# Second and third norm of an encoder layer: row blocks transposed by DMA in place of TensorE, with three row buffers in place of two

### What is the reference?

```python
x = x + 0.5 * swiglu(rmsnorm(x, g_ff1), w_ff1_in, w_ff1_out)     # D_FF = 5632
h = rmsnorm(x, g_mix)                                            # second norm
proj = h @ w_in                                                  # 11264 columns
# proj -> window attention, Hyena convolution, memory attention, three gates -> merged
x = x + merged @ w_out
x = x + 0.5 * swiglu(rmsnorm(x, g_ff2), w_ff2_in, w_ff2_out)     # third norm inside
x = rmsnorm(x, g_post)
```

### What was edited?

In the second and third norm the 16 tiles of a block are transposed by 16 DMA issues from SyncE, each from the normed row's buffer to the destination tile, 32 KB each, with no PSUM bank and no copy. The destination is tracked in 16 parts per block instead of two. Each of the two stages has three row buffers instead of two. The other norms keep TensorE.

```diff
--- before.py
+++ after.py
@@ -320,10 +320,10 @@
     pass
 
 def TK(x, tb):
-    return [x.R((tb * 4 + i, h)) for i in range(4) for h in range(2)]
+    return [x.R((tb * 4 + i, k)) for i in range(4) for k in range(16)]
 
 def T1(x, t):
-    return [x.R((t, h)) for h in range(2)]
+    return [x.R((t, k)) for k in range(16)]
 
 def chunked(ap2d):
     return ap2d.rearrange("(k p) n -> p k n", p=128)
@@ -417,6 +417,12 @@
 
 def norm_scale_T(K, C, row, row_r, gb, xb, sm, dst, dst_r, t, banks, lane=None):
     K.stt(xb.t[:], row, sm.t[:, 2:3], gb.t[:], ALU.mult, ALU.mult, r=list(row_r) + [sm.R(), gb.R()], w=[xb.R()], lane=lane)
+    if banks is None:
+        for k in range(16):
+            o = dst[:, k, t * 128:(t + 1) * 128]
+            K.P.add("sp", lambda e, o=o, k=k: e.dma_start(out=o, in_=xb.t[:, k * 128:(k + 1) * 128], transpose=True), r=[xb.R()], w=[dst_r[k]], dma=True,
+                    cost=370.0, nbytes=32768, lane="xt")
+        return
     for h in range(2):
         b = banks[h]
         pv = K.bankb(b).rearrange("p (k c) -> p k c", c=128)
@@ -424,9 +430,9 @@
             K.tr(pv[:, k, :], xb.t[:, (h * 8 + k) * 128:(h * 8 + k + 1) * 128], C.identb.t[:], r=[xb.R(), C.identb.R()], w=K.B(b), lane="x")
         o = dst[:, h * 8:(h + 1) * 8, t * 128:(t + 1) * 128]
         if h == 0:
-            K.acopy(o, pv, r=[], w=K.B(b) + [dst_r[0]], lane=lane)
+            K.acopy(o, pv, r=[], w=K.B(b) + dst_r[:8], lane=lane)
         else:
-            K.vcopy(o, pv, r=[], w=K.B(b) + [dst_r[1]], lane=lane)
+            K.vcopy(o, pv, r=[], w=K.B(b) + dst_r[8:], lane=lane)
 
 def load_grow(K, gb, g_row):
     K.load(gb.t[:], g_row, w=[gb.R()])
@@ -536,7 +542,7 @@
             for nb in range(4):
                 K.load(w2r[nb].t[:], chunked(w_out[j0 * 128:(j0 + 12) * 128, nb * 512:(nb + 1) * 512]), w=[w2r[nb].R()], q="pool", lane="ml2")
     A.free(slots, sg, xnT)
-    rows = [A.at("m_row", (128 + 8 * i) * KB, [128, D], F32) for i in range(2)]
+    rows = [A.at("m_row", o, [128, D], F32) for o in (128 * KB, 152 * KB, 136 * KB)]
     gb = A.at("m_gb", 144 * KB, [128, D], F32)
     xb = [A.at("m_xb", o, [128, D], BF16) for o in (160 * KB, G0 + 60 * KB)]
     g_row = norm[0] if norm is not None else final[0]
@@ -547,7 +553,7 @@
     else:
         ot = [A.at("m_ot", X0 + 8 * i * KB, [128, D], F32) for i in range(2)]
     for t in range(16):
-        row = rows[t % 2]
+        row = rows[t % 3]
         K.load(row.t[:], xs[t * 128:(t + 1) * 128, :], r=[K.DR(xkey, t, nb) for nb in range(4)], w=[row.R()])
         for nb in range(4):
             for k in range(12):
@@ -558,7 +564,7 @@
         norm_rows(K, C, row.t[:], [row.R()], b, sm, lane="x")
         if norm is not None:
             K.store(xs[t * 128:(t + 1) * 128, :], row.t[:], r=[row.R()], w=[K.DR(xkey, t, nb) for nb in range(4)])
-            norm_scale_T(K, C, row.t[:], [row.R()], gb, b, sm, hT.t, T1(hT, t), t, (4, 5), lane="x")
+            norm_scale_T(K, C, row.t[:], [row.R()], gb, b, sm, hT.t, T1(hT, t), t, None, lane="x")
         else:
             o = ot[t % 2]
             K.stt(o.t[:], row.t[:], sm.t[:, 2:3], gb.t[:], ALU.mult, ALU.mult, r=[row.R(), sm.R(), gb.R()], w=[o.R()], lane="x")
@@ -1147,12 +1153,12 @@
         K.tt("dve", x.t[:], K.bank(b), x.t[:], ALU.add, r=[], w=K.B(b) + [x.R()])
         K.store(xs[t * 128:(t + 1) * 128, 0:512], x.t[:], r=[x.R()], w=[rr])
     A.free(xr, w0)
-    rows = [A.at("r_row", (178 + 8 * i) * KB, [128, D], F32) for i in range(2)]
+    rows = [A.at("r_row", o * KB, [128, D], F32) for o in (178, 186, 56)]
     gb = A.at("r_gb", 194 * KB, [128, D], F32)
     xb = [A.at("r_xb", (48 + 4 * i) * KB, [128, D], BF16) for i in range(2)]
     load_grow(K, gb, g_row)
     for t in range(16):
-        row = rows[t % 2]
+        row = rows[t % 3]
         dr = [K.DR("xs", t, nb) for nb in range(4)]
         K.load(row.t[:], xs[t * 128:(t + 1) * 128, :], r=dr, w=[row.R()])
         for i in range(3):
@@ -1164,7 +1170,7 @@
         sm = C.sm[t % 4]
         norm_rows(K, C, row.t[:], [row.R()], xb[t % 2], sm, lane="x")
         K.store(xs[t * 128:(t + 1) * 128, :], row.t[:], r=[row.R()], w=dr)
-        norm_scale_T(K, C, row.t[:], [row.R()], gb, xb[t % 2], sm, mg.t, T1(mg, t), t, (4, 5), lane="x")
+        norm_scale_T(K, C, row.t[:], [row.R()], gb, xb[t % 2], sm, mg.t, T1(mg, t), t, None, lane="x")
     A.free(rows, gb, xb, w1)
 
 NCOL = 88
```

### What did one profiled run look like?

One profiled execution on the slowest core, in us unless ns is written; L12 is line 12 of the kernel. 1 busy time (PEld: TensorE's weight loads), 2 busy tenths in 40 slices (PEclk: granted clock), 3 DMA queues, 4 the chain that ended last, 5 costly groups with the idle time before them and its releaser, 6 DMA issues.

```text
span 6110.4 us, 79535 instructions; the slowest of 8 cores (6020.7 to 6110.4 us)
## 1 busy us (share of the span) xinstructions
PE 5831.1 (95%) x29196; PEld 2802.1 (46%) x29196; DVE 2104.4 (34%) x2903; ACT 1011.0 (17%) x1587; POOL 438.1 (7%) x448
## 2 busy tenths in 40 slices
PE   5999999999999999999999997889999999999999
PEld 2444444444444444744444443334444444444444
DVE  5333333321111356264767665324101210111014
ACT  3111001111000146343121121002100000000011
POOL 1000000000000000130111110000000000000000
PEclk9999999999999999999999998999999999999999
DMA  6555787564883353455677775696233753259316
GB/s 157 103 108 118 164 212 140 118 114 75 179 126 36 118 167 73 100 162 141 167 182 182 178 194 149 141 205 214 29 42 50 183 99 42 42 140 179 47 47 195
DMA packets 606969, 782.03 MB, mean 128 GB/s; under 512 B 60920, under 2 KB 407160, under 8 KB 585724
## 3 DMA queue, kind: packets, MB, share of 16 engines
q1 hardware_dynamic: 253468, 573.12, 31.3%
q0 software_dynamic: 353120, 203.83, 26.6%
HBM read 765.69 MB, written 214.96 MB: 160 GB/s over the span
## 4 chain that ended last, share of the span: by engine, by line
PE 84%; DMA 10%; DVE 3%; issue 1%; ACT 0%; SPq 0%; POOL 0%; DVEq 0%; ACTq 0%; POOLq 0%
PE psum L360 83%; DMA xs_scr<-m_xr_v 2%; DMA p_wb_v<-w_br_a 2%; DMA g_dec_v<-c_dec 1%; DMA q_sg_v<-sb_scr 1%; DMA g_mt_v<-c_fwd 1%; PE psum L363 1%; DVE d_t_v L386 1%; DMA k_scr<-g_ko_v 1%; DMA m_row_v<-xs_scr 0%; DVE n_xb_v L389 0%; DVE d_u_v L386 0%; DMA m_xr_v<-x 0%; DMA w_sl_v<-w_in 0%; DMA xs_scr<-m_row_v 0%
## 5 line engine op out<-in xcount | busy, mean ns | idle before, releaser
L360 PE MATMUL psum<-xnT_v,m_w_v 128*128 128x512 bf16 x5632 | 1269.0, 383 | 1.5 <-DVE m_xr_v L389 1.5
L360 PE MATMUL psum<-hT_v,w_sl_v 128*128 128x512 bf16 x5248 | 1227.9, 382 | 19.8 <-DMA w_sl_v<-w_in 17.9
L360 PE MATMUL psum<-mg_v,m_w_v 128*128 128x512 bf16 x5632 | 1216.4, 379 | 0.0
L360 PE MATMUL psum<-m_w_v,m_gT_v 128*128 128x512 bf16 x4096 | 899.5, 381 | 6.2 <-DVE m_xr_v L389 6.2
L360 PEld LDWEIGHTS psum<-mg_v,m_w_v 128*128 128x128 bf16 x5632 | 551.0, 98 | 664.0
L360 PEld LDWEIGHTS psum<-xnT_v,m_w_v 128*128 128x128 bf16 x5632 | 547.5, 99 | 648.4 <-issue 40.8
L386 DVE TENSOR_TENSOR m_gT_v<-psum,m_sg_v 128x512 bf16<-128x512 f32 x352 | 243.3, 691 | 1738.9 <-PE psum L360 1738.7
L360 PEld LDWEIGHTS psum<-hT_v,w_sl_v 128*128 128x128 bf16 x5248 | 516.6, 99 | 622.7 <-issue 43.1
L378 ACT ACTIVATE m_sg_v<-psum 128x512 f32<-128x512 f32 x352 | 210.5, 598 | 2573.9 <-PE psum L360 2567.0
L360 PEld LDWEIGHTS psum<-m_w_v,m_gT_v 128*128 128x128 bf16 x4096 | 400.0, 98 | 485.5 <-issue 17.8
L389 DVE SCALAR_TENSOR_TENSOR m_xr_v<-psum,m_xr_v 128x512 f32<-128x512 f32 x256 | 176.7, 691 | 622.4 <-PE psum L360 370.1
(11 more groups left out here) (156 smaller groups left out, 3751.3 us busy)
## 6 DMA issues: line engine op xcount, KB each, us to landing
m_w_v<-w_ff_in POOLq DMA_DIRECT2D x84, 1024.0 KB, 17.4
xs_scr<-m_xr_v SPq DMA_DIRECT2D x256, 256.0 KB, 5.3
g_mt_v<-c_fwd SPq DMA_DIRECT2D x192, 256.0 KB, 4.1
m_xr_v<-xs_scr SPq DMA_DIRECT2D x192, 256.0 KB, 5.1
w_sl_v<-w_in POOLq DMA_DIRECT2D x44, 1024.0 KB, 15.2
m_w_v<-w_ff_out POOLq DMA_DIRECT2D x16, 2048.0 KB, 23.0
m_row_v<-xs_scr SPq DMA_DIRECT2D x32, 1024.0 KB, 9.0
k_scr<-g_ko_v SPq DMA_DIRECT2D x48, 512.0 KB, 4.7
```

What stands on the lines that cost most here:

```text
L360: self.P.add("pe", lambda e: e.matmul(out, lhsT=lhsT, rhs=rhs, start=start, stop=stop), r=r, w=w, cost=c, lane=lane or self.lane)
```

### What were the times without the change?

| | us |
|---|---|
| median of 3 timed runs (lowest to highest) | 6124.31 (6116.59 to 6411.3) |
| profiled execution, its own time | 6111.87 |
| span of its slowest core | 6110.4 |
| TensorE matmul busy in that span | 5831.1 (95%) |
| VectorE, ScalarE, GpSimd busy | 2104.4, 1011.0, 438.1 |
| DMA queue of SyncE, share of 16 DMA engines | 31.3% |

### What did the forecast say?

The prediction took TensorE to set the pace in both changed stages, with DMA engines becoming tighter. It set an 80 us loss in place of a 28 us gain, with 6,095 us if transfers hide, and predicted 6,200 us, range 6,090 to 6,460.

### Did it help?

The edit cost 5.4% of the run time.

The change makes the kernel slower: it took 6423.76 and 6484.57 us, a ratio to the kernel before of 1.0545 with a 95% interval of 1.033 to 1.0761.

A forecast was written before the change was run, and what follows sets the result against it.

The forecast's parts named there:

- TensorE leads and the transposes on it cost 0.89 us per block: In both changed stages TensorE sets the pace; 16 transposes between long matmul runs take 0.89 us of it per block.
- the 28 us: Forecast gain in the two changed stages: 0.89 us taken from TensorE in each of 32 blocks.
- 18 issues need 5.8 us of SyncE per block, which fits: SyncE's queue: 16 transposes, a load and a store at about 0.32 us each need 5.8 us per block.
- the DMA engines would be the tight place, up to 8.3 us more per block: Engines behind SyncE's queue: 2,048 packets per block at 65 ns, 14.6 to 16 us in all against 10.4 us of matmuls.
- The 80 us of the sum: Forecast loss in the changed stages from loaded DMA engines: about 2.5 us on each of 32 blocks.
- the sentence on a clear loss: SyncE's transposes pass singly at over a microsecond, some 21 us per block, near 6,440 us; slower by over 2%: 0.45.
- its 2.5 us per block: Half the DMA engines' excess over 10.4 us of matmuls per block, halved because shares may count overlapping transfers twice.
- the 6,095 us of full hiding: Forecast kernel time if the new transfers in the two changed stages hide entirely: about 6,095 us.
- More transfers as such: Rival in the plain-copy test: 512 more DMA transfers, or new order and waits, cost; ratio still over 1.03; no chance given.
- Mixing transposes with the row's load and store in one queue: Rival when ScalarE issues row transfers: loads queued behind transposes starve TensorE; 6,090 to 6,150 us expected; no chance given.
- A price for having any transposes there: Rival in the half-tiles test: a per-block price for mixing, whatever the number; ratio over 1.025; no chance given.

### Why was the prediction wrong?

**The main cause.** Each DMA transpose instruction holds SyncE's queue for 1.19 us, whether it moves one tile of 32 KB or two, and 16 per block of 128 rows make that queue the slowest part of two stages that TensorE had led. In the changed kernel 16 transposes, a load and a store took SyncE 22.4 us per block, and TensorE needs 10.4 us. In a run of that kernel with the load and the store issued from ScalarE instead, the time stayed at 6454.87 us. With two tiles per instruction, and so half the instructions for the same bytes, the kernel took 6109.65 us, where the changed one took 6423.76 and 6484.57 and the kernel before, on the chip of that run, 6064.27 to 6124.38.

**The sum, as it came out.** From the first transpose to the last the second norm's stage grew from 171.7 to 359.3 us and the third's from 171.2 to 364.5 us, together 381 us. At the end of the third some 60 us were hidden: TensorE ran on without a break from 4588.8 us, while transposes were issued until 4649.3. That leaves about 320 us, and the profiled spans of the slowest cores differ by 312 us (6110.4 to 6422.2).

**That TensorE leads and the transposes on it cost 0.89 us per block: right.** They are gone from it, but the 28 us could not show, since TensorE was no longer last. With two tiles per instruction 28 us were taken from TensorE, and it idled for 43 us more in these two stages than before (23.4 and 29.0 us after 3.1 and 6.3), while its matmuls there took 11 us longer (338.8 and 232.6 us after 334.8 and 225.5): some 26 us more in all.

**That 18 issues need 5.8 us of SyncE per block, which fits: wrong, and this is the step that failed.** It took the 0.32 us for which a row load holds SyncE as the price of a transpose. The median transpose held the queue for 1.19 us, with 1.28 us from one start to the next in a run, and longer ones after the load: 21 us for 16, and 22.4 us with the load and the store. A plain issue isn't one price either: as copies from one place on the chip to another the same transfers held SyncE for 0.55 us each, 8.8 us for 16. That kernel took 6194.99 us; there a second wait was the larger part of the chain (58.1% in the second norm), that for the row load, since an issue waits until the one eight before it on its queue has landed.

**That the DMA engines would be the tight place, up to 8.3 us more per block: wrong by a factor of about three.** In 14 us with the packets of 11 transposes and nothing else the engines were 13.8% busy: 14 x 0.138 / 11 = 0.18 us per transpose, 2.8 us for 16. The count of packets was near (2,048 per block forecast, 2,560 measured); their price was not, 18 ns in this window (14 us x 16 engines x 0.138 over 1,760 packets) where 65 ns had been estimated from larger ones. In both stages their share fell, from 0.56 and 0.68 to 0.46 and 0.45. The 80 us of the sum were for engines that would finish last; with 2.8 us more per block they did not, and the real cost, about four times those 80 us, stood only in the sentence on a clear loss. The sum also counted its 2.5 us per block from the 10.4 us of a block without transposes, so that they add to the 6,095 us of full hiding and give 6,175, not 6,200; this alters no step.

**The way named for a clear loss, transposes one after another at over a microsecond each, some 21 us per block and 6,440 us: this is what happened,** with 22.5 us per block and 6424 to 6485 us. It had a chance of 0.45 (slower by over 2%), a time within 2% had 0.53. The range's upper end of 6,460 us, which lies between the two measured times, goes with this sentence and not with the sum. The Trainium skill, "VectorE: DVE Perf Modes", section "The three transpose paths", gives 1,309 ns for this transpose. The trace agrees with that as a pace, 1.28 us from start to start; one transpose took 2.3 us to land.

**The rivals.** More transfers as such: in small part at most, as plain copies they left the kernel at 6194.99 us, 71 to 131 us above the one before, not over 300, and part of that is the wait for the row load. Mixing transposes with the row's load and store in one queue: no, with load and store issued from ScalarE the kernel took 6454.87 us. A price for having any transposes there: no, with 8 of 16 tiles back on TensorE the loss was 0.9% (0.2 to 1.7%). The third row buffer and the finer tracking were in all four kernels, also in the one at 6109.65 us, so they are not the cause of the loss; what they do by themselves wasn't tried. Why one instruction holds the queue for 1.19 us isn't shown either, only that a second tile adds 14 ns to it.

### What carries over to other kernels?

Price work that moves to a DMA queue by the time that each instruction holds the issuing engine, with the form of that instruction: the time of another form isn't a stand-in, and neither is the load of the DMA engines, which here fell while the queue was full. Sixteen instructions of 1.19 us against 10.4 us of matmuls decide the case before any byte is counted. If the price is per instruction, put more tiles into one: here two per instruction took back nearly all of a loss of over 300 us. That fits the Trainium skill, "DMA: Bandwidth & Descriptors", section "Rules for kernel authors", which asks to coalesce small transfers; in this case it was the issue, not the transfer, that gained (8 issues of 1.20 us per block after 16 of 1.19, while the queue moved the same 590 MB). By what TensorE still idled and how long its matmuls took, some 26 us were left, less than the 60 us by which the runs of the kernel before differ. Then look again for what waits in the same queue: with plain copies it was the eighth issue behind a row load.

### What was not expected of the hardware?

- A transpose of 128 by 256 holds the issuing queue for 1.20 us, one of 128 by 128 for 1.19 us.
- A plain copy of 32 KB within the chip's memory holds it for 0.55 us, a row load of 1 MB from HBM for 0.32 us.
- TensorE's clock fell with the waits: 0.74 and 0.81 granted over the two stretches where it had 1.00 before. One block in the timeline of the changed kernel (start us, length us, and in brackets the wait before it):

```profile
2160.85 4.42 PE L360 MATMUL psum<-m_w2r_v,m_gT_v 128*128 128x512 bf16 x10 [10.40 <-DVE m_row_v L389]
...
2165.50 8.31 PE L360 MATMUL psum<-m_w2r_v,m_gT_v 128*128 128x512 bf16 x37 [0.22 <-issue]
```

  After a wait of 10.40 us 10 matmuls took 4.42 us, the next 37 took 8.31 us: 0.44 and 0.22 us each, the lower (1.2 GHz) and the higher (2.4 GHz) of its two levels. It cost little here: at 12.7 us these matmuls still ended well within the block's 22.4 us, which SyncE set.
